# Eight sample tokens' recurrent states: worked through in each pass instead of after the last one

### What is the reference?

```python
# retention, per sample b and head h
S_new = S * chunk_dec + k (outer) v          # 128 x 128
out   = q @ S_new
# RWKV-7, per sample b and head h (a = -kk, b = kk * a)
sa = einsum('bhij,bhj->bhi', S, a)
S  = S * w + sa (outer) b + v (outer) k      # 64 x 64, [value, key]
y  = einsum('bhij,bhj->bhi', S, r)
# both: head norm, gates, then merged @ w_out
```

### Which lines change?

The sample recurrences of tile i are now worked out inside the passes:

- In the front of tile i DVE copies six vectors of the 8 samples to `svec`, PE transposes them in one instruction, ACT copies the 48 rows to `vtok`, and POOL writes them to memory (`scr_k`, `scr_v`), waits until they are there, and reads them back spread over the partitions: the 8 retention values to all 128 (`vrows`, 512 KB), five RWKV vectors of the two heads to 64 partitions each (`key`, 640 KB twice).
- Retention: ACT decays the loaded state in place; DVE adds key times spread value for each sample (8 instructions, `snew`). The product with the queries, its mean and its variance move into the back of the next pass (`os_mm`, `omean_mm`, `ovar_mm`).
- RWKV: the state of two heads is loaded per pass (`sst`, 256 KB), and nine DVE steps on 128 x 512 stand in the back, `state_steps` at four places. The samples' outputs land in columns 256 to 263 of `ys` and take the prompt's way through norm, gate and `w_out`.
- `pool_tail`, the trips through `scr_vec` and `scr_y`, and the 64-wide normalisation at the end are gone.

The core of the diff:

```diff
+        NKEY, NVEC = 5, 6
+        svec = buf("svec", [P, NVEC, B])
+        vsmp = buf("vsmp", [P, B])
+        vtok = buf("vtok", [NVEC * B, P])
+        key = buf("key", [P, NKEY, B, HD])
+        vrows = buf("vrows", [P, B, P])
+        sst, sprod = buf("sst", [P, B, HD]), buf("sprod", [P, B, HD])
+        ssa = buf("ssa", [P, B])
+        scr_k = nc.dram_tensor("scr_k", [KT, 2, NKEY * B * HD], F32, kind="Internal").ap()
+        scr_v = nc.dram_tensor("scr_v", [KT, B * P], F32, kind="Internal").ap()
...
+
+                past(pe, "snew_ready", n)
+                for b in range(B):
+                    last = mm(pe, M[3][:, b:b + 1], snew[:, b, :], qr[:, TP + b:TP + b + 1], True, True)
+                last.then_inc(sem("os_mm"), 1)
...
+
+                past(pe, "os_copy", n)
+                mm(pe, M[3][:, 0:T], mean128[:], os_[:], True, True).then_inc(sem("omean_mm"), 1)
...
+
+                past(pe, "o_sq", n)
+                mm(pe, M[3][:, 0:T], mean128[:], osq[:], True, True).then_inc(sem("ovar_mm"), 1)
...
+                past(pe, "o_root", n)
...
+                    if c == 2:
+                        settle(pe)
+                        done(pe, "svec_ready", i)
+                        nc.tensor.transpose(M[2][0:NVEC * B, 0:P], svec[:].rearrange("p m b -> p (m b)"), ident[:]).then_inc(sem("vt_mm"), 1)
...
-                mm(pe, M[1][:, 0:TP], mean64[:], ys[:, 0:TP], True, True).then_inc(sem("ymean_mm"), 1)
+                past(pe, "state_done", n)
+                mm(pe, M[1][:, 0:T], mean64[:], ys[:], True, True).then_inc(sem("ymean_mm"), 1)
...
-                nc.tensor.transpose(M[0][0:B, 0:P], kr[:, TP:T], ident[:])
-                nc.tensor.transpose(M[0][0:B, P:2 * P], vr[:, TP:T], ident[:]).then_inc(sem("kv8_mm"), 1)
                 project(pe, i, U_GA, 1)
+                done(pe, "vt_ready", i)
...
-                done(pe, "vdiag_ready", i)
-                vflat = vdiag[:].rearrange("b c d -> b (c d)")
-                mm(pe, M[0][:, :], ks8[:, 0, :], vflat[:, 0:512], True, True)
-                mm(pe, M[3][:, :], ks8[:, 0, :], vflat[:, 512:1024], True, True).then_inc(sem("kv_mm"), 1)
                 project(pe, i, U_GB, 0)
-                done(pe, "snew_ready", i)
-                for b in range(B):
-                    last = mm(pe, M[5][:, TP + b:TP + b + 1], snew[:, b, :], qr[:, TP + b:TP + b + 1], False, True, True)
-                last.then_inc(sem("o_mm"), 1)
                 project(pe, i, U_GB, 1)
-                done(pe, "o_copy", i)
-                mm(pe, M[0][:, 0:T], mean128[:], os_[:], True, True).then_inc(sem("omean_mm"), 1)
...
-            if back:
-                past(act, "ovar_mm", n)
-                A.activation(ors[:], M[3][:, 0:T], ACT.Sqrt, bias=eps[:, 0:1]).then_inc(sem("o_root"), 1)
...
+                past(act, "os_mm", n)
+                A.copy(os_[:, TP:T], M[3][:, 0:B]).then_inc(sem("os_copy"), 1)
...
+                past(act, "oc_ready", n)
+                A.activation(osq[:], oc[:], ACT.Square).then_inc(sem("o_sq"), 1)
+                past(act, "ovar_mm", n)
+                A.activation(ors[:], M[3][:, 0:T], ACT.Sqrt, bias=eps[:, 0:1]).then_inc(sem("o_root"), 1)
...
+                done(act, "vt_mm", i)
+                last_pass(act, "vt_sent", 32 * i)
+                A.copy(vtok[:], M[2][0:NVEC * B, 0:P]).then_inc(sem("vt_ready"), 1)
...
                 past(act, "yvar_mm", n)
-                A.activation(yrs[:, 0:TP], M[2][:, 0:TP], ACT.Sqrt, bias=eps[:, 1:2]).then_inc(sem("y_root"), 1)
-            if front:
+                A.activation(yrs[:], M[2][:, 0:T], ACT.Sqrt, bias=eps[:, 1:2]).then_inc(sem("y_root"), 1)
+                act.sem_inc(sem("y_root_seen"), 1)
+            elif front:
+                act.sem_inc(sem("y_root_seen"), 1)
+            if front:
+                act.wait_ge(sem("sin_in"), 16 * (i + 1))
+                A.activation(sin_, sin_, ACT.Copy, scale=dcol[:, 2:3]).then_inc(sem("sin_decayed"), 1)
...
-                done(act, "oc_ready", i)
-                A.activation(osq[:], oc[:], ACT.Square).then_inc(sem("o_sq"), 1)
...
+            def state_steps(*steps):
+
+                for s_ in steps:
+                    if s_ == 0:
+                        dve.wait_ge(sem("keys_in"), 32 * n)
+                        dve.wait_ge(sem("sst_in"), 16 * n)
+                    else:
+                        dve.wait_ge(sem("state_step"), n * 9 + (s_ - 9))
+                    if s_ in (0, 7):
+                        ins = V.tensor_tensor(sprod[:], sst[:], key[:, 2 if s_ == 0 else 4], mult)
+                    elif s_ in (1, 8):
+                        ins = V.tensor_reduce(ssa[:] if s_ == 1 else ys[:, TP:T], sprod[:], AX_X, add)
+                    elif s_ == 2:
+                        ins = V.tensor_tensor(sst[:], sst[:], key[:, 0], mult)
+                    elif s_ in (3, 5):
+                        ins = V.tensor_tensor(sprod[:], (ssa if s_ == 3 else vsmp)[:].unsqueeze(2).broadcast_to([P, B, HD]), key[:, 3 if s_ == 3 else 1], mult)
+                    else:
+                        ins = V.tensor_tensor(sst[:], sst[:], sprod[:], sub if s_ == 4 else add)
+                    ins.then_inc(sem("state_step"), 1)
+                if s_ == 8:
+                    dve.wait_ge(sem("state_step"), n * 9)
+                    dve.sem_inc(sem("state_done"), 1)
...
+                state_steps(0, 1, 2)
...
+                state_steps(3, 4)
...
+                past(dve, "omean_mm", n)
+                V.tensor_tensor(oc[:], os_[:], M[3][:, 0:T], sub).then_inc(sem("oc_ready"), 1)
...
+                state_steps(5, 6)
...
+                state_steps(7, 8)
...
+                    if c == 1:
+                        done(dve, "v_copy", i)
+                        last_pass(dve, "vt_mm", i)
+                        V.tensor_copy(vsmp[:], vx[:, TP:T])
+                        for m, src in enumerate((ep, kmod, kk, ba, r, vr)):
+                            last = V.tensor_copy(svec[:, m, :], src[:, TP:T])
+                        last.then_inc(sem("svec_ready"), 1)
...
-                done(dve, "ks8_ready", i)
-                V.tensor_tensor(vdiag[:], ks8[:, 1:2, :].broadcast_to([B, B, P]), diag8[:], mult).then_inc(sem("vdiag_ready"), 1)
...
+                done(dve, "sin_decayed", i)
                 last_pass(dve, "snew_sent", 16 * i)
-                done(dve, "kv_mm", i)
-                for half, bank in enumerate((M[0], M[3])):
-                    bs = slice(4 * half, 4 * half + 4)
-                    last = V.scalar_tensor_tensor(out=snew[:, bs, :], in0=sin_[:, bs, :], scalar=dcol[:, 2:3], in1=v4(bank), op0=mult, op1=add)
+                if back:
+                    past(dve, "os_mm", n)
+                dve.wait_ge(sem("vrows_in"), 16 * (i + 1))
+                for b in range(B):
+                    last = V.scalar_tensor_tensor(out=snew[:, b, :], in0=vrows[:, b, :], scalar=kr[:, TP + b:TP + b + 1], in1=sin_[:, b, :], op0=mult, op1=add)
                 last.then_inc(sem("snew_ready"), 1)
...
-                done(dve, "omean_mm", i)
-                V.tensor_tensor(oc[:], os_[:], M[0][:, 0:T], sub).then_inc(sem("oc_ready"), 1)
...
+            if n is not None:
+                settle(eng)
+                past(eng, "state_done", n)
+                eng.dma_start(heads(rwkv_out, n - 1), sst[:]).then_inc(sem("sst_sent"), 16)
+                eng.wait_ge(sem("sst_sent"), 16 * n)
+                eng.sem_inc(sem("sst_free"), 1)
+            if i is not None:
+                settle(eng)
+                eng.dma_start(sst[:], heads(rwkv_in, i)).then_inc(sem("sst_in"), 16)
+                settle(eng)
+                done(eng, "vt_ready", i)
+                eng.dma_start(scr_k[bass.ds(i, 1)].rearrange("o h (q k) -> q (o h) k", k=HD), vtok[0:NKEY * B, :].rearrange("q (h k) -> q h k", h=2)).then_inc(sem("vt_sent"), 16)
+                settle(eng)
+                eng.dma_start(scr_v[bass.ds(i, 1)].rearrange("o (b v) -> (o b) v", b=B), vtok[NKEY * B:NVEC * B, :]).then_inc(sem("vt_sent"), 16)
+                last_pass(eng, "snew_ready", i)
+                eng.wait_ge(sem("vt_sent"), 32 * (i + 1))
+                eng.sem_inc(sem("vt_there"), 1)
+                settle(eng)
+                eng.dma_start(vrows[:].rearrange("p b v -> p (b v)"), scr_v[bass.ds(i, 1), :].broadcast_to([P, B * P])).then_inc(sem("vrows_in"), 16)
+                for h in range(2):
+                    settle(eng)
+                    eng.dma_start(key[HD * h:HD * h + HD].rearrange("p m b k -> p (m b k)"),
+                                  scr_k[bass.ds(i, 1), h, :].broadcast_to([HD, NKEY * B * HD])).then_inc(sem("keys_in"), 16)
...
-            sp.dma_start(scr_y, y1).then_inc(sem("scr_y_in"), 16)
-            sp.wait_ge(sem("scr_y_in"), 16)
-            sp.dma_start(ytok, scr_y.rearrange("(b h) c -> b (h c)", b=B)).then_inc(sem("ytok_in"), 16)
```

(7 more changed lines are left out.)

221 lines of the change are left out of this document (38 added, 183 removed).

### Where does the old version spend its time?

One profiled execution on the slowest core, in us unless ns is written; L12 is line 12 of the kernel. 1 busy time (PEld: TensorE's weight loads), 2 busy tenths in 40 slices (PEclk: granted clock), 3 DMA queues, 4 the chain that ended last, 5 costly groups with the idle time before them and its releaser, 6 DMA issues. The chain is left out here.

```text
span 897.6 us, 15940 instructions
## 1 busy us (share of the span) xinstructions
PE 770.6 (86%) x6295; PEld 525.2 (59%) x6295; DVE 412.8 (46%) x964; ACT 210.7 (23%) x445; POOL 75.0 (8%) x71
## 2 busy tenths in 40 slices
PE   3799999999999999999999979835588779877974
PEld 1577777777777777777777756413554334423421
DVE  3133555546546546545555477875321232223224
ACT  3131413505315324235145040002010001000002
POOL 0000000000000000000000019960000000000000
PEclk9999999999999999999999999967598989889987
DMA  9824324324225224233242250223999999999961
GB/s 287 253 81 136 99 72 126 90 70 122 71 71 143 72 80 132 71 98 96 73 135 77 85 169 2 72 96 114 418 420 415 415 417 419 415 416 417 419 244 48
DMA packets 112605, 167.32 MB, mean 186 GB/s; under 512 B 7633, under 2 KB 91819, under 8 KB 103996
## 3 DMA queue, kind: packets, MB, share of 16 engines
q1 hardware_dynamic: 108876, 158.96, 49.8%
q0 software_dynamic: 1664, 4.98, 1.8%
q10 hardware_dynamic: 2032, 2.93, 1.0%
HBM read 158.43 MB, written 8.43 MB: 186 GB/s over the span
## 5 line engine op out<-in xcount | busy, mean ns | idle before, releaser
L277 PE MATMUL bank<-room,wall 128*128 128x264 f32 (+1 forms) x1152 | 292.3, 400 | 10.8 <-PEq L140 6.0
L277 PEld LDWEIGHTS bank<-room,wall 128*128 128x128 f32 x1152 | 212.4, 191 | 61.8 <-issue 16.5
L1590 PE MATMUL bank<-ring,xg 128*32 128x512 f32 x512 | 72.1, 726 | 36.4 <-DMA ring<-in_expert_w_up_dram 35.4
L1590 PEld LDWEIGHTS bank<-ring,xg 128*32 128x32 f32 x512 | 20.2, 130 | 87.6 <-issue 87.6
L1566 PEld LDWEIGHTS bank<-G,xn 128*128 128x128 f32 x384 | 44.8, 197 | 9.6 <-issue 5.9
L1566 PE MATMUL bank<-G,xn 128*128 128x128 f32 x384 | 46.3, 282 | 3.6 <-DVE GW L1814 3.6
L1842 DVE SCALAR_TENSOR_TENSOR th<-th,bank 128x256 f32<-128x256 f32 x8 | 3.4, 421 | 97.4 <-ACT th L1688 97.4
L1627 PE MATMUL bank<-y,GT 128*128 128x512 f32 x96 | 45.8, 612 | 1.0 <-issue 0.9
L277 PEld LDWEIGHTS bank<-xn 64*64 64x64 f32 x768 | 31.5, 136 | 12.8 <-issue 12.8
L1831 DVE TENSOR_TENSOR x<-x,bank 128x512 f32<-128x512 f32 (+1 forms) x48 | 32.8, 684 | 12.2 <-PE bank L1627 12.2
L277 PE MATMUL bank<-wall,merged 128*128 128x512 f32 (+1 forms) x128 | 36.1, 562 | 2.6 <-DVE merged L1351 2.6
(11 more groups left out here) (356 smaller groups left out, 1184.9 us busy)
## 6 DMA issues: line engine op xcount, KB each, us to landing
wall<-in_w_in_dram SPq DMA_DIRECT2D x72, 512.0 KB, 3.8
ring<-in_expert_w_gate_dram SPq DMA_DIRECT2D x32, 1024.0 KB, 17.7
ring<-in_expert_w_up_dram SPq DMA_DIRECT2D x32, 1024.0 KB, 18.6
ring<-in_expert_w_down_dram SPq DMA_DIRECT2D x32, 1024.0 KB, 22.8
room<-in_state_ret_dram SPq DMA_DIRECT2D x8, 512.0 KB, 4.9
out_ret_s_dram<-room POOLq DMA_DIRECT2D x8, 512.0 KB, 3.8
wall<-in_w_out_dram SPq DMA_DIRECT2D x8, 512.0 KB, 3.5
room<-in_state_rwkv_dram SPq DMA_DIRECT2D x1, 2048.0 KB, 8.5
```

Source lines behind the costliest of these rows:

```text
L277: return nc.tensor.matmul(out, lhsT, rhs, start=start, stop=stop, skip_group_check=loose)
L1590: last = mm(MB[e * CAP:(e + 1) * CAP, :], xg[:, b, kk, e * CAP:(e + 1) * CAP], w, start=(kk == 0), stop=(kk == KT - 1))
```

### How fast was the old version?

| | us |
|---|---|
| median of 3 runs | 897.56 |
| the profiled execution | 899.27 |
| its span, first to last instruction | 897.6 |
| prologue | 0 to 43.7 |
| first pass and six mixed ones | 43.7 to 467.1 |
| the seventh mixed pass | 467.1 to 528.5 |
| back-only pass, sample recurrence, w_out, barrier | 528.5 to 617.5 |
| MoE | 617.5 to 897.6 |

### What did the forecast say?

PE's list was taken to bound the passes, the kernel being a sum of stages. Passes 18.9 plus tail 19.4 gave 38.3 us less: span 859.3, profiled 861.0, median 859.3; range 846 to 880, about 8 in 10.

### Faster or slower?

The kernel now needs 4.0% less time.

| | before | after |
|---|---|---|
| median of the runs beside each other | 898.28 (4 runs) | 862.96 (4 runs) |
| ratio, 95% interval | | 0.9603 (0.9579 to 0.9626) |
| the profiled execution, its span | 899.27, 897.6 | 861.61, 860.0 |

The kernel became 4% faster: 35.3 us less between the medians, where 38.3 were forecast, and 862.96 us, where 859.3 was forecast. In a second group of runs on one chip it took 862.22 (0.9596, 0.9579 to 0.9613).

A forecast was written before the change was run, and what follows sets the result against it.

The forecast's parts named there:

- PE's list sets the pass: Mixed passes: PE busy 61.67 of 62.64 us, DVE with room; 2.16 less per pass, seven times, 15.1.
- The variance's wait: Back of the pass: PE waits for `o_sq` between mean and variance, 0.45 us added, bounds 0 and 1.2.
- The wait ahead of U_R: RWKV lora: most of PE's 0.56 us wait goes as the retention's root and reciprocal move away; 0.48 less.
- the late mix: Pass junction: DVE's work behind the new states comes later, holding the first mix and U_A; 0.3 us, bounds 0 and 1.
- Front-only and seventh pass: Front-only pass 3.8 us less, its query products returning in the tail; the seventh counted like other mixed passes, 2.16 less.
- State steps hidden: Back: nine DVE steps of 0.65 us, 5.9 in all, fit DVE's gaps ahead of chain sums; uncovered, up to 5.9 a pass.
- The trip: Values' rows through memory to `vrows`: 8.8 us, wanted 13.4 after the rows are ready, 4.6 to spare.
- The rival's point of decision: Late-trip rival, chance 0.09: `vrows` lands late, each us costs 8; gain used up at a trip of 18.2 us.
- The rule that spoke against it: POOL's DMA issues slow beside DVE copies: 12.4 us more on the trip, 7.8 late, some 24 slower; left out.
- The tail: Last projection to MoE phase, 88.9 us before: 20.1 + 1.2 - 1.9 = 19.4 less.
- the first 42.2 us change little: Tail up to the end of the back-only pass with its `w_out` parts: 1.2 us less, bounds 4 less and 3 more.
- The passes-give-nothing rival: DVE's chain at the pass end replaces PE as bound, only the tail gains: 878.2; chance of 870 to 886, 0.15.

The follow-up runs named there:

- pe_price: Changed kernel with two unread products (8 x 128 by 512, shapes of the removed value spread) put back behind each front's retention products; 869.25 us, ratio 0.9662.
- snew_late: Changed kernel with the eight new-state instructions moved from between y and the gates to behind the masks of the next back; 855.72 us, ratio 0.9524.
- double_steps: Changed kernel with a second 512-wide DVE multiply into a spare tile behind each of the nine state steps; 862.86 us, ratio 0.9604.
- early_fill: Changed kernel with a block of w_in multiplied once more, unread, ahead of PE's wait for the masks in the back-only pass; 856.63 us, ratio 0.9546.
- again: The changed kernel run again with no edit; 862.22 us, ratio 0.9596.
- filler: Changed kernel with one w_out part multiplied twice more ahead of PE's wait for the masks in the back-only pass; 862.48 us, ratio 0.9607.
- two_hops: Changed kernel with the values' rows copied through memory two more times ahead of `vrows`; 891.06 us, ratio 0.9926.

### Why was the prediction right, and where it was not?

**PE's list sets the pass: right, with luck in the terms.** 2.16 per pass was forecast, 2.27 measured, and `pe_price` puts the same products back at the expected price in its profile. The variance's wait is 0.33 for 0.45. But two terms at the junction were wrong. The wait ahead of U_R did not go because the retention's root left ACT, as I had it: where PE doesn't wait for the mix of k (the first mixed pass, all of `snew_late`) it is still 0.56. It goes only where the late mix takes its place, and the late mix costs 0.6 a period, not 0.3 (`snew_late` gains that much without it, though the 0.56 is back). Together the two were to give 0.18 a pass; from U_W's first product to U_R's the changed kernel takes 1.93 (391.60 to 393.53) where the one before took 1.45 (410.84 to 412.29), 0.48 more. So these two missed by 0.66 a pass. What made up for it was not in the sum: PE's projections take 0.6 less a pass than before, beyond the 0.41 (four halves in one row take 7.39, 442.57; halves by themselves took 1.95 to 2.05 each).

**Front-only and seventh pass: two slips that cancel.** The mean, its variance and the wait between (0.45 + 0.55 + 0.41) left the front-only pass too, which I had counted only for the query products: 5.6 for 3.8 (1.4 of the difference; the rest is open). In turn the seventh pass got them without losing any before its last projection: 0.7 for 2.16. Together 6.3 for 6.0.

**State steps hidden: right.** 0.69 each, 0.72 apart (0.65 forecast), no wait for the keys, and by `double_steps` twice as many would be hidden.

**The trip: right in size.** 7.7 us for the estimated 8.8, 4.7 to spare for 4.6 (wanted 12.5 after the rows are ready, not 13.4). The wait of 3.3 in the first pass, whose front has no y ahead of the new states, was not foreseen; PE doesn't feel it. The rival's point of decision was wrong: I had a draw at a trip of 18.2 us. With 14.1 us (453.49 to 461.51, and 6.1) the kernel is still 0.7% faster than before, with 21.6 (432.30 to 449.20, and 4.7) it is 5.8% slower; a line between them gives a draw at 15.0, an estimate. What I left out is the first pass, where the trip had no time to spare, and what PE loses on its clock behind some of the waits.

**The rule that spoke against it.** The five new issues on POOL took 0.52 to 0.67 us each, and the store of the new states 913 ns in the median beside DVE's gates, as the 902 before. The Trainium skill (SBUF — State Buffer, "SBUF: two separate sides") gives some 3100 ns for a DMA from GpSimd beside a copy of DVE's. No issue of this trace comes near, so leaving the term out was right; but the rule itself isn't tested, since in the 24.7 us of the new issues DVE ran for 5.2 us on products and scalings and made no copy. My estimate from the Trainium skill's figure was wrong as well: only three of the five issues lie ahead of the landing of `vrows`, so it comes to 7.4 us and not 12.4 on top, and 2.8 late, not 7.8.

**The tail: the step that failed.** Its second part (20.1 less for the samples' state and trip, 1.9 more for DVE's branch) was right: from the start of `w_out` to the MoE phase 46.7 became 27.8, 18.9 less for 18.2. But "the first 42.2 us change little ... I take 1.2 less" was wrong: they became 44.9. With 2.8 us of new products in it, 1.2 less takes 4.0 for granted, from an earlier start of the masked products and from an idle POOL. The start gave 2.7 (9.9 from the last projection to them, then 7.2), because DVE has the new states and the gates ahead of the masks; `snew_late` takes 2.1 of the wait away. And from the first masked product to `w_out` (538.57 to 570.88 before, 513.77 to 551.43 after) it took 5.3 more, where the new products are 2.8. The clock accounts for the rest: behind the wait of 4.94 the first products took 11.5 us in place of 7.3 (granted 0.50), 4.2 more, while before it cost 1.7 in the same place (an estimate: granted 0.74 for 2.0 us and 0.59 for 2.9). `early_fill` shows that the clock is the cause: with PE busy up to 1.2 us ahead of them the same products run at 1.00 and the tail is 4.2 shorter than in `again`. My sum had no term for it.

**The passes-give-nothing rival** was right in one thing: the end of DVE's chain did become the bound at the junction, by 0.6 us per pass (`snew_late`) and by a wait of 4.94 in the back-only one, not by the whole gain.

### What carries over to other kernels?

When a chain on another engine takes over a wait of PE, price it twice: the wait, and the half clock that may stand behind it, which here cost another 4.2 to 5.6 us behind 4.94, 1.5 behind 15.14, 1.7 behind 2.31 and nothing behind 2.45. Put new work of that engine behind the first thing that PE asks of it in the next pass, not ahead of it: the same eight instructions cost 6.5 us more at the end of one pass than a few instructions later. And work without any use can make a kernel faster if it starts at once in such a gap (`early_fill`); waiting for a load itself, it did not (`filler`).

### What did the runs show of the hardware that was not expected?

- Granted clock: behind PE's idle 4.94 us it was at 0.50 for 9.3 us of PE's work in one profile of the same kernel and for 12 in the next (0.53 in the mean of 12.8), behind 15.14 for 3.3, though PE was busy in all of that time, with the same small products at first. Behind waits of 2.36 and 2.45 ahead of U_A it stayed at 1.00, behind 2.12, 2.31 and another of 2.45 it fell to 0.50.
- A copy of 4 KB within memory took 2.5 us from issue to issue with the DMA engines idle, and 4.15 to 4.75 at a share of 0.5 to 0.7; 512 KB as one 4 KB row to 128 partitions landed after 4.7 to 4.9 us in the changed kernel, and after 4.9 to 6.4 in `two_hops`, mostly beside such loads.
- The 32 KB store of the prompt's state, issued on POOL's queue right behind 1.25 MB of keys, landed after 9.0 us in the median, where it had taken 1.9 before. POOL's next store follows it, but that waited for DVE's new states in six passes and for this landing in one, and nothing of PE's did:

```profile
out_rwkv_p_dram<-zout POOLq DMA_DIRECT2D x8, 32.0 KB, 9.0
```
